# A hybrid SSD and attention layer on eight cores: DRAM scratch laid out by token cell and partition, sums of decays broadcast by direction

**Profiler page.** One profiled execution on the slowest core, in us unless ns is written; L12 is line 12 of the kernel. 1 busy time (PEld: TensorE's weight loads), 2 busy tenths in 40 slices (PEclk: granted clock), 3 DMA queues, 4 the chain that ended last, 5 costly groups with the idle time before them and its releaser, 6 DMA issues. The chain is left out here.

```text
span 1035.2 us, 11630 instructions; the slowest of 8 cores (1015.7 to 1035.2 us)
## 1 busy us (share of the span) xinstructions
PE 867.1 (84%) x4389; PEld 633.8 (61%) x4389; DVE 664.9 (64%) x686; ACT 370.2 (36%) x636; POOL 411.3 (40%) x255
## 2 busy tenths in 40 slices
PE   4886998869999999999998484678479999999596
PEld 1376898858878888888887453344234343444285
DVE  1268997423676557755676164898387677777683
ACT  2384565232233433343334111011024444445441
POOL 1337653012354225432345206631315666556440
PEclk9978998979999999999999796798569899999799
DMA  7981121242243324342335469740693634000101
GB/s 222 314 248 58 57 72 57 62 131 62 59 122 90 103 66 122 77 122 77 91 89 141 148 199 251 212 157 0 134 207 105 167 110 127 11 11 6 61 21 41
DMA packets 123747, 114.11 MB, mean 110 GB/s; under 512 B 7305, under 2 KB 110633, under 8 KB 122923
## 3 DMA queue, kind: packets, MB, share of 16 engines
q1 hardware_dynamic: 106827, 96.06, 33.6%
q10 hardware_dynamic: 16864, 17.30, 4.9%
HBM read 88.93 MB, written 24.42 MB: 109 GB/s over the span
## 5 line engine op out<-in xcount | busy, mean ns | idle before, releaser
L1202 DVE SCALAR_TENSOR_TENSOR cm_y<-cm_cells,cols,cm_y 128x2336 f32<-128x2336 f32 x40 | 163.7, 4092 | 1.4
L728 PE MATMUL cm_acc<-h_hi,cm_w_hi 128*128 128x512 f32 (+1 forms) x400 | 153.8, 384 | 12.1 <-DVE first_lo L85 7.0
L729 PE MATMUL cm_acc<-h_lo,cm_w_hi 128*128 128x512 f32 (+1 forms) x400 | 151.8, 380 | 0.0
L2282 DVE TENSOR_REDUCE at_top<-at_ps_max 128x2 f32<-128x1024 f32 (+1 forms) x80 | 85.5, 1112 | 57.7 <-PE at_ps_max L2149 57.2
L2238 ACT ACTIVATE at_prob<-at_ps_s 128x512 f32<-128x512 f32 x144 | 80.5, 597 | 112.5 <-PE at_ps_s L2129 111.3
L1143 POOL TENSOR_TENSOR cm_w_lo<-cm_w_raw,cm_w_hi 128x1024 fp32r<-128x1024 f32 x27 | 96.4, 3572 | 24.5 <-ACT cm_w_hi L1011 23.0
L730 PE MATMUL cm_acc<-h_hi,cm_w_lo 128*128 128x512 f32 (+1 forms) x280 | 105.6, 377 | 0.0
L2085 POOL TENSOR_TENSOR at_sum_pool<-at_sum_pool,at_prob 128x1024 f32<-128x1024 f32 x32 | 77.6, 2425 | 68.9 <-ACT at_prob L2238 67.6
L728 PEld LDWEIGHTS cm_acc<-h_hi,cm_w_hi 128*128 128x128 f32 x400 | 79.0, 197 | 26.4 <-DVE first_lo L85 7.4
L729 PEld LDWEIGHTS cm_acc<-h_lo,cm_w_hi 128*128 128x128 f32 x400 | 79.2, 198 | 12.3
L2176 PE MATMUL at_ps_o<-at_prob,at_v 128*64 128x512 f32 x288 | 81.1, 645 | 0.0
(11 more groups left out here) (270 smaller groups left out, 2078.9 us busy)
## 6 DMA issues: line engine op xcount, KB each, us to landing
cm_w_raw<-in_w_in_dram SPq DMA_DIRECT2D x27, 512.0 KB, 5.0
ow_xb<-xb_t SPq DMA_DIRECT2D x10, 1280.0 KB, 12.2
xb_t<-cm_y ACTq DMA_DIRECT2D x10, 1152.0 KB, 5.0
staging<-in_ada_w_dram SPq DMA_DIRECT2D x4, 2048.0 KB, 24.7
x_low<-in_x_t_dram SPq DMA_DIRECT2D x4, 2048.0 KB, 19.3
ou_early_raw<-in_w_out_dram SPq DMA_DIRECT2D x16, 512.0 KB, 7.2
first_w<-in_w_in_dram SPq DMA_DIRECT2D x9, 512.0 KB, 4.8
at_k_hi<-k_t SPq DMA_DIRECT2D x8, 576.0 KB, 10.2
```

Of the source, the lines that this page charges most:

```text
L728: pe.matmul(bank, w_hi[:, k], h_hi[:, k, tok:tok + width], start=(k == 0), stop=False)
L729: pe.matmul(bank, w_hi[:, k], h_lo[:, k, tok:tok + width], start=False, stop=False)
L1202: dve.scalar_tensor_tensor(out, src[:, k:k + width], tap, out, ALU.mult, ALU.add).then_inc(done, 1)
L2282: dve.tensor_reduce(top[:, r:r + 2, x:x + 1], pair, AX.X, ALU.max).then_inc(chunk_top, 1)
```

**Starting point.**

| Quantity | Value |
|---|---|
| span of the profiled execution, slowest core | 1035.2 us (cores: 1015.7 to 1035.2) |
| PE busy | 867.1 us (84%) |
| DVE busy | 664.9 us (64%) |
| POOL busy | 411.3 us (40%) |
| ACT busy | 370.2 us (36%) |
| DMA packets | 123747, 114.11 MB, of these 110633 under 2 KB |
| ssd stage, first load issued to the last DVE result | 584.5 to 730.6 us |

**Task.**

```python
xbc = silu(dwconv_centred(xbc_raw, conv_w, conv_b))      # x, B, C of every token
dt = softplus(dt_raw + dt_bias)
X = xs * dt;  a = dt * a_neg;  a_cs = cumsum(a)          # within chunks of 128 tokens
chunk_states = einsum(B, exp(a_cs[-1] - a_cs), X)        # summed over all chunks before (and behind)
lmat = exp(where(tril, a_cs[l] - a_cs[s], -inf))
y_diag = einsum((C B^T) * lmat, X)
y_off = einsum(C, exp(a_cs), entering_state)
y = y_diag + y_off + d_skip * x                          # both directions added
y_s = rms_norm(y * silu(z), ssd_norm_g)
out = x + gate * (concat([attention * silu(g), y_s]) @ w_out);  return rms_norm(out, final_g)
```

**Modification.** The scratch tensors get another order of dimensions, and their stores and loads follow: `xb_t` from [tile, partition, token] to [cell of 256 tokens, partition, tile, token], C and z from [tile, partition, token] to [partition, tile, token]. A partition's part of a block is thereby one stretch of 10 KB in DRAM where it was ten of 1 KB; the pieces that the stores write stay 1 KB long. The broadcasts of the sums are two of 2 MB, one for each direction and all 256 tokens, in place of four of 1 MB, one for each direction and each half of the tokens. They are issued behind the loads of blocks 3 and 4, where the four stood behind blocks 3 to 6. POOL waits for each direction by itself.

```diff
-        plain = [(off_c + g * P, dram["c"][g]) for g in range(GROUPS)]
+        plain = [(off_c + g * P, dram["c"][:, g]) for g in range(GROUPS)]
...
-        plain += [(OFF_Z + m * P, dram["z"][m]) for m in range(WIDTH // P)]
+        plain += [(OFF_Z + m * P, dram["z"][:, m]) for m in range(WIDTH // P)]
...
-                act.dma_start(dram["xb"][j].rearrange("p (b c) -> p b c", c=OWN),
+                act.dma_start(dram["xb"][:, :, j].rearrange("b p c -> p b c"),
                               y[:].rearrange("p (b c) -> p b c", c=CELL)[:, :, 0:OWN]).then_inc(y_stored, 16)
...
-        cs_landed = [sem(f"ow_cs_landed{c}") for c in range(OWN_TILES)]
+        cs_landed = [sem(f"ow_cs_landed{d}") for d in range(2)]
...
-        src = dram["xb"].rearrange("m p t -> p m t")
-        own = slice(OWN_AT, OWN_AT + OWN)
+        src = dram["xb"]
...
-                sync.dma_start(xb[:, m % 2], src[:, :, starts[m]:starts[m] + OWN]).then_inc(landed[m % 2], 16)
+                sync.dma_start(xb[:, m % 2], src[starts[m] // OWN]).then_inc(landed[m % 2], 16)
...
-            sync.dma_start(bt[:], src[:, X_T:, own]).then_inc(b_landed, 16)
-            sync.dma_start(ct[:], dram["c"].rearrange("m p t -> p m t")).then_inc(c_landed, 16)
+            sync.dma_start(bt[:], src[OWN_CELL][:, X_T:]).then_inc(b_landed, 16)
+            sync.dma_start(ct[:], dram["c"]).then_inc(c_landed, 16)
...
-                if m < 3 + 2 * OWN_TILES:
-
-                    c, d = (m - 3) // 2, (m - 3) % 2
-                    cut = slice(c * P, (c + 1) * P)
-                    sync.dma_start(sums[d][:, :, cut], dram["cs"][d * SSD_HEADS:(d + 1) * SSD_HEADS, cut].unsqueeze(
-                        0).broadcast_to([P, SSD_HEADS, P])).then_inc(cs_landed[c], 16)
+                if m < 3 + 2:
+
+                    d = m - 3
+                    sync.dma_start(sums[d][:], dram["cs"][d * SSD_HEADS:(d + 1) * SSD_HEADS].unsqueeze(
+                        0).broadcast_to([P, SSD_HEADS, OWN])).then_inc(cs_landed[d], 16)
...
-            sync.dma_start(z[:], dram["z"].rearrange("m p t -> p m t")).then_inc(z_landed, 16)
+            sync.dma_start(z[:], dram["z"]).then_inc(z_landed, 16)
...
             for c in range(OWN_TILES):
-
-                pool.wait_ge(cs_landed[c], 2 * 16)
-
                 for d in range(2):
+
+                    pool.wait_ge(cs_landed[d], 16)
                     here = sums[d][:, :, c * P:(c + 1) * P]
...
-            "xb": scratch("xb_t", [XB_TILES, P, TOK]), "c": scratch("c_t", [GROUPS, P, OWN]),
-            "gate": scratch("gate_t", [WIDTH // P, P, OWN]), "z": scratch("z_t", [WIDTH // P, P, OWN]),
+            "xb": scratch("xb_t", [TOK // OWN, P, XB_TILES, OWN]), "c": scratch("c_t", [P, GROUPS, OWN]),
+            "gate": scratch("gate_t", [WIDTH // P, P, OWN]), "z": scratch("z_t", [P, WIDTH // P, OWN]),
```

**Predicted.** The ssd stage's first half was taken as bound by transfers, its second by DVE; 12 us (sums) + 4 (DVE's idle time) - 1 (overlap) = 15 us gained, giving 1020 us, range 1010 to 1029.

**Outcome.** Change in run time: -0.96%.

The changed kernel takes 1027.77 us in the median of 21 runs, the kernel before 1037.68 us in the median of 21; the ratio is 0.9904, with a 95% interval of 0.9882 to 0.9927. That is 9.9 us (7.6 to 12.2) in the right direction, against a forecast of 15. The ratio leaves disturbed executions out.

The account below looks back on a forecast made before the run.

Parts of the forecast that it names:

- The step on the sums: ssd stage, first half: DVE takes both directions' sums at about 626 us instead of 637.8, 12 us gained.
- The rate that I took: Loads of the ssd stage's first half: 330 GB/s once they are long pieces.
- The first block: Start of the ssd stage: the first block lands some 3 us earlier, already held in the 34 us.
- the 11.2 MB that I counted: ssd stage: both directions' sums need 11.2 MB ahead of them, 34 us, landing near 619 us instead of 630.6.
- The 240 GB/s that I gave the kernel before: First half of the ssd stage before the change: about 17.3 MB took some 72 us, thus 240 GB/s.
- both of POOL's subtractions: ssd stage: POOL's two subtractions, 7.2 us, follow the landing of both directions' sums, ahead of DVE's step.
- DVE's idle 4 us behind it: ssd stage: most of DVE's idle 3.75 us at 647.8 us goes too, entered in the sum as 4.
- The overlap of POOL and DVE: ssd stage: POOL and DVE overlap more and slow each other a little, a cost of 1 us.
- The second half of the stage: ssd stage, 651.5 to 704 us: bound by DVE, which has no idle time; its work is unchanged.
- the loads still to come: ssd stage, second half: 11.6 MB in 35 us hide under DVE's 58 us.
- The stores: Columns stage: the stores keep their 1 KB pieces, so nothing is counted there.
- The rival: ssd stage: long pieces bring no rate, POOL starts near 640 us, DVE waits 10 us more; 1045 us, no separate chance.

**Why the prediction was right in its direction and too high in its size.**

The forecast was 1020 us, a gain of 15 us in the ssd stage from longer pieces. The kernel took 1027.77 us against 1037.68, a ratio of 0.9904 (0.9882 to 0.9927), thus 9.9 us, of which 7.4 show in the ssd stage of the two profiled executions. Times in this section are counted from the issue of the stage's first load and are medians over the eight cores of a profiled execution, unless a core is named.

**The main cause.** The gain comes from the length of the pieces that the transfers read and write, and more from the broadcasts of the sums (512 bytes to 16 KB) than from the blocks of x and B (1 KB to 10 KB). With everything of the change kept, its order too, and only the broadcasts cut back into pieces of 512 bytes, the kernel took 1029.89 us, a ratio of 0.9954, and the stage's last DVE step came at 142.3 us, against 135.9 with the change and 143.3 before it. With everything kept and only the blocks read in pieces of 1 KB, the ratio was 0.9942 and the last step at 139.6. The title of the change puts the layout first; the layout without the new broadcasts had a ratio of 0.9972 (0.9940 to 1.0005), the new broadcasts without the layout 0.9944. The ratios of these kernels lie close together and their intervals touch, so the parts are read from the times within the stage: DVE's first step on the sums came later on all eight cores with the short broadcasts (4.6 to 8.0 us), and on seven of eight with the short blocks (3.0 us by the medians). Whether the pieces delay the sums by the time that each packet takes or by holding up SP at the issues was not taken apart; the last section has both.

**The step on the sums was mis-sized: 12 us forecast, 4.9 measured.** The forecast was that both directions' sums are there 34 us into the stage, by 330 GB/s from the start, and that DVE's first step on them comes 12 us earlier. It came at 46.3 us where it came at 51.2. The forward sums were there at 32.5, but the backward ones only at 42.7. The windows of the slowest core, before and, in the second fence, in the changed kernel, show why; their stages start at 584.5 and 581.9 us (columns: window, its length, DVE busy and its instructions, granted clock, busy share of the transfer engines, GB/s):

```profile
584.50:604.50 20.00, 7.57 (x9) 0.66 0.74 230
604.50:624.50 20.00, 12.42 (x11) 0.94 0.69 181
624.50:630.60 6.10, 1.22 (x1) 0.63 0.96 231
```

```profile
581.90:601.90 20.00, 9.13 (x10) 0.74 0.71 230
601.90:621.90 20.00, 10.89 (x9) 0.96 0.95 286
621.90:631.90 10.00, 1.23 (x1) 0.84 0.99 342
```

The rate that I took holds only where the engines are busy all the time: 342 GB/s at a share of 0.99. In the first 20 us the share is 0.71, because the loads of blocks 2 and 3 wait for blocks that PE has yet to turn, and the rate is 230, the same as before the change. The first block, forecast to land some 3 us earlier, landed at 7.1 us where it had landed at 6.9. The change raises the rate only behind that, from 181 to 286 GB/s on these cores and from 219 to 322 in the median over all cores. When the backward sums had landed, at 628.4 us, 4.6 + 5.7 + 2.2 = 12.5 MB had moved by these windows, in 46.5 us: 270 GB/s. That is also more than the 11.2 MB that I counted, as block 5 and gate weights, issued behind the sums, moved beside them. The step that failed is thus a rate of long pieces at full load applied to a stretch in which the queue runs dry. Two smaller readings were off as well. The 240 GB/s that I gave the kernel before were 217 by the trace, as the eighth block landed only after the 72 us. And I let both of POOL's subtractions (7.2 us) follow the last sums, but the forward one was done by then and only 3.6 us followed, which by luck hid part of the delay. The late issue of the second broadcast is not to blame for itself: with both issued ahead of block 3 the sums no longer held DVE, but blocks did, DVE's step came at 48.5, and the ratio stayed at 0.9904. The order by direction has a part in it, as POOL then needs 4 MB of sums and not 2: with the old order by token half in pieces of 8 KB the step came at 43.6, and the kernel took 1023.68 us (0.9889).

**DVE's idle 4 us behind it was forecast to go, and did not.** Its idle time from that step to its first step on the own chunk (the part of the stage that works on the core's own tokens) was 3.3 us before and 3.6 after; on the slowest cores the gap before the state's addition was 3.75 and 3.94. PE's products end it, not a transfer: it stayed between 2.9 and 3.8 us in all eight kernels. I read a wait in the transfer-bound half as one on transfers without following what ended it.

**The overlap of POOL and DVE was forecast to cost 1 us, and gave back 3.1.** The stretch from DVE's first step on the sums to its first step on the own chunk shrank from 61.3 to 58.2 us, and its busy time in it from 57.7 to 54.6, with the same 36 instructions. The two steps shown here became 3.4 us shorter between them in the median over the cores, and DVE's product ahead of them 0.5 us longer. Before, POOL waited for the second half of the sums and then worked in a stretch where DVE was busy. These are DVE, and behind it POOL, in the kernel before:

```profile
657.26 4.75 DVE L1758 TENSOR_TENSOR ow_w<-ow_w,ow_sums 128x2048 f32<-128x2048 f32 x1
661.93 4.09 DVE L1770 TENSOR_SCALAR ow_squares<-ow_ada_gate,silu_c 128x1024 f32<-128x1024 f32 x1
```

```profile
656.25 9.22 POOL L1494 TENSOR_TENSOR ow_sums<-ow_sums,own_cols 128x2048 f32<-128x2048 f32 x2 [8.99 <-DMA ow_sums<-cs_rows]
```

And these are the same three in the changed kernel:

```profile
651.81 2.85 DVE L1755 TENSOR_TENSOR ow_w<-ow_w,ow_sums 128x2048 f32<-128x2048 f32 x1
654.58 2.38 DVE L1767 TENSOR_SCALAR ow_squares<-ow_ada_gate,silu_c 128x1024 f32<-128x1024 f32 x1
```

```profile
641.44 7.17 POOL L1491 TENSOR_TENSOR ow_sums<-ow_sums,own_cols 128x2048 f32<-128x2048 f32 x2
```

POOL's second pair of subtractions now runs without a wait and falls for more than half of its length into DVE's idle 3.94 us; it takes 7.17 us in place of 9.22, and DVE's two steps take 5.23 in place of 8.84. The runs bear it out: where POOL's second pair started within 10 us of DVE's first step on the sums, the stretch took 58.2 to 58.6 us, in five kernels of either order and either length; where it started 16 us behind it, in the kernel before and in that with the layout alone, it took 61.3 and 61.5. With both broadcasts ahead of block 3 the pair started before DVE's step, and the stretch took 56.5. The Trainium skill says in "SBUF — State Buffer", section "Who interferes with whom", that a DVE instruction with two inputs in SBUF contends with a GpSimd instruction that reads SBUF. The trace agrees as far as it goes, with the 4.75 us against 2.85 for DVE's product of two such tensors; no run tried what in the chip makes them slow each other.

**What was right.** The second half of the stage is bound by DVE: the loads still to come, forecast at 11.6 MB and 10.7 by the windows above, hid under it. The stores, which keep their pieces of 1 KB, cost nothing more: the stages ahead took 576.6 us before and 576.1 after. The rival, that long pieces bring no rate while POOL waits for all 4 MB (1045 us), did not come. Its second half is real, though: with the new layout and the sums in pieces of 512 bytes, DVE's step on them came at 53.2 us in the new order and at 49.7 in the old one (51.2 before the change). The terms of the stage were 12 + 4 - 1 by the forecast and 4.9 - 0.3 + 3.1 by the traces, which is 7.7, against 7.4 measured at the end of the stage, as medians need not add up. The misses on the idle time and on the overlap offset each other by luck, 4 - 1 forecast and -0.3 + 3.1 measured, and that on the sums remains.

**What to carry to other kernels.**

Look for the shortest pieces in a queue, not for the largest tensor: 4 MB of broadcasts in pieces of 512 bytes cost 6.4 us of the stage here, and 13 MB of blocks in pieces of 1 KB cost 3.7, each measured with the other one long. Take a rate of transfers only together with the busy share of the stretch to which it is applied. When a step on a second engine waits for data, see where its work lands once the wait is gone: in idle time of its neighbour it is free, beside a busy one it lengthens both.

**What the runs showed of the hardware that was not expected.**

A piece has a cost of its own. Over the 120 us from the stage's first load, and in the median over the cores, the packets of the stage's queue (q1) took 66.8 us of all 16 engines with the change, 73.3 with the broadcasts in pieces of 512 bytes (7,966 packets more) and 72.9 with the blocks in pieces of 1 KB (11,646 more), for the same 23.22 MB. Worked out, 6.5 x 16 / 7,966 gives 13 ns for each further packet of the broadcasts, and 6.1 x 16 / 11,646 gives 8 ns for each of the blocks. The Trainium skill says in "DMA: Bandwidth & Descriptors", section "Why small descriptors are slow (HBM only)", that each packet has a fixed overhead of about 3 cycles; by the 850 MHz of the same page that would be an estimated 3.5 ns. The direction agrees, and the measured 8 and 13 ns are larger, so the measurement decides. The Trainium skill gives on the same page, section "Specifications", 512 bytes as the least transfer for line rate; here pieces of 512 bytes were not the best, as the stage of the two kernels that differ in the broadcasts' pieces shows (its last step at 142.3 and 135.9 us, ratios 0.9954 and 0.9904).

Short pieces also hold up the engine that issues the transfers. SP's issues in the first 90 us of the stage took 54.2 us in all before the change and 11.8 with it, 35.0 with the broadcasts in pieces of 512 bytes and 34.0 with the blocks in pieces of 1 KB. The longest single issue took 7.2 to 9.5 us on the eight cores before and 0.7 to 2.0 with the change. How much of the stage this costs was not measured apart from the packets.

The clock of PE took one core's gain away: its stage ended at 145.6 us, where the same core had 144.0 before. In the profiled execution of the changed kernel, this core, the slowest, reached its first DVE step on the own chunk 108.6 us into the stage and its last DVE step 37.0 us later, while the other seven needed 30.4 to 32.3. Its windows for PE (window, length, PE busy and instructions, granted clock, busy share of transfers, GB/s), and behind them the same windows of core 5:

```profile
685.00:692.00 7.00, 6.34 (x40) 0.75 0.01 2
692.00:704.00 12.00, 12.00 (x37) 0.58 0.00 0
```

```profile
685.00:692.00 7.00, 7.00 (x33) 1.00 0.00 0
692.00:704.00 12.00, 8.83 (x25) 0.98 0.00 0
```

Between 692 and 704 us PE of that core had a granted clock of 0.58, most of it at the lower of the two levels, 1.2 GHz, while it was busy all the time; core 5 had 0.98 there. One core with such a tail was in five of the eight profiled executions, and none in that of the kernel before. What sets it off was not tried.
